# Strassen's scheme for the prompt's projection out of cross attention, with a sample product dealt out between its pieces, and the final squares one activation sooner

## The edit

The prompt's projection out is done by the same seven-product scheme as w_out, in four pairs of tiles: `out_product` on TensorE, the kept partial sums on ScalarE (`out_kept`), the additions on VectorE (`out_added`), the row mixtures on GpSimd, and four mixtures of the weights on VectorE (`out_sum`), sixteen pieces set into turns 3 to 8 of cross attention. G1 to G7 are the seven products; a pair's G4 and G3 follow G1 of the next pair. The first sample product (`sample_out(0, ...)`) is dealt out in four pieces around the last two prompt products, turns, routes and the affinities; the other three follow. The sample's additions, scalings and turns move to other rounds of the top-k. The two halves of w_xo are loaded earlier, and some buffers move; HT shares its place with OT. At the kernel's end, beside the last expert, the squares of the final norm start after activation 4 instead of 5, two per activation.

```diff
-        WXO = [at(40, KD, 512), at(100, KD, 512)]
-        HT = at(60, KD, T)
+        WXO = [at(76, KD, 512), at(40, KD, 512)]
+        XD1, XD2, XD4, XD3 = at(60, 4, 512), at(68, 4, 512), at(92, 4, 512), [at(kb, 512) for kb in (58, 116, 118, 192)]
+        XROWS = [[at(100 + 6 * b + 2 * i, 4, P) for i in range(3)] for b in range(2)]
+        XKEPT = [at(kb, 512) for kb in (56, 112, 114)]
+        HT = OT
...
+            sp.dma_start(WXO[0], blocked(a["w_xo"][0], 0, 512)).then_inc(sem["wx_in_0"], 16)
             sp.dma_start(WXV[1], blocked(a["w_xkv"][0], D + 512, 512)).then_inc(sem["wxv_in_1"], 16)
             sp.wait_ge(sem["vm_mm"], 8)
-            sp.dma_start(WXO[0], blocked(a["w_xo"][0], 0, 512)).then_inc(sem["wx_in_0"], 16)
-            sp.wait_ge(sem["xs_mm"], NT)
             sp.dma_start(WXO[1], blocked(a["w_xo"][0], 512, 512)).then_inc(sem["wx_in_1"], 16)
...
+            pool.wait_ge(sem["xs_mm"], NT)
+            for i in range(XPAIRS):
+                a1, a2, b1, b2 = (OT[:, k:k + 4, tiles[t]] for t in (2 * i, 2 * i + 1) for k in (0, 4))
+                s1, s2, s4 = XROWS[i % 2]
+                pool.wait_ge(sem["ot_ready"], 2 * XORDER.index(2 * i + 1) + 2)
+                if i >= 2:
+                    pool.wait_ge(sem["xo2_mm"], xo_done(i - 2, G3))
...
-            def cross_project_out(q):
-
-                t, n = XO_JOBS[q]
-                wait(f"wx_in_{n}", 16)
-                wait("ot_ready", 2 * XORDER.index(t) + 2)
-                if q >= 4:
-                    wait("x2_ready", q - 3 if q < XO_PROMPT + 2 else q - 1)
-                product(PS[:, xo_bank(q), :], [(OT[:, k, tiles[t]], WXO[n][:, k, :]) for k in range(KD)]).then_inc(sem["xo2_mm"], 1)
+            XO_SUMS = 4 * KD + 4 + 4 * PAIRS
+
+            def out_product(i, which):
+
+                (a1, a2), (b1, b2) = ([OT[:, k:k + 4, tiles[t]] for k in (0, 4)] for t in (2 * i, 2 * i + 1))
+                s1, s2, s4 = XROWS[i % 2]
+                l, r, bank = {G1: (a1, WXO[0][:, 0:4, :], i % 2), G2: (a2, WXO[0][:, 4:KD, :], 2), G3: (s4, WXO[1][:, 4:KD, :], 3),
+                              G4: (b2, XD4, i % 2), G5: (s1, XD1, 3), G6: (s2, XD2, i % 2), G7: (b1, XD3, i % 2)}[which]
+                if which == G1:
+                    if i == 0:
+                        wait("wx_in_0", 16)
+                    wait("ot_ready", 2 * XORDER.index(2 * i + 1) + 2)
+                    if i >= 2:
+                        wait("x2_ready", x2_done(i - 2, C21))
+                if which == G2 and i:
+                    wait("x2_ready", x2_done(i - 1, C11))
+                if which == G5 and i:
+                    wait("x2_ready", x2_done(i - 1, C12))
+                if which == G6:
+                    wait("pool_sums", XO_SUMS + 4 * (i + 1))
+                    wait("wo_kept", 3 * (PAIRS + i) + 1)
+                    if i == 0:
+                        wait("wx_in_1", 16)
+                        wait("act_sums", 32)
+                if which == G7:
+                    wait("wo_kept", 3 * (PAIRS + i) + 2)
+                if which == G4:
+                    wait("wo_kept", 3 * (PAIRS + i) + 3)
+                if which == G3:
+                    wait("x2_ready", x2_done(i, C22))
+                for k in range(4):
+                    last = pe.matmul(PS[:, bank, :], l[:, k, :], r[k] if which == G7 else r[:, k, :],
+                                     start=(k == 0 and which in (G1, G2, G5)), stop=(k == 3),
+                                     skip_group_check=which in (G3, G4, G6, G7))
+                last.then_inc(sem["xo2_mm"], 1)
+
+            def sample_out(j, ks):
+
+                t, n = NTP + j // 2, j % 2
+                if ks[0] == 0:
+                    if j == 0:
+                        wait("ot_ready", 2 * NTS)
+                    wait("x2_ready", x2_done(XPAIRS - 2, C21) if j == 0 else x2_done(XPAIRS - 1, C21) if j == 1 else 4 * XPAIRS + j - 1)
+                for k in ks:
+                    last = pe.matmul(PS[:, j % 2, :], OT[:, k, tiles[t]], WXO[n][:, k, :], start=(k == 0), stop=(k == KD - 1))
+                if ks[-1] == KD - 1:
+                    last.then_inc(sem["xo2_mm"], 1)
...
                 if i == NT - 1:
-                    cross_project_out(0)
+                    out_product(0, G1)
                 cross_turn(i)
-            cross_project_out(1)
+            out_product(0, G2)
             cross_values(NT - 1)
...
-            for q in range(2, XO_PROMPT):
-                cross_project_out(q)
-                if q in X2_AT:
-                    turn_rows(N_FFN + X2_AT.index(q))
-                if q - 1 in X2_AT:
-                    route(X2_AT.index(q - 1))
+            for i in range(XPAIRS):
+                if i:
+                    out_product(i, G1)
+                    out_product(i - 1, G4)
+                    out_product(i - 1, G3)
+                    out_product(i, G2)
+                out_product(i, G6)
+                if i:
+                    turn_rows(N_FFN + 2 * i - 2)
+                out_product(i, G5)
+                if i:
+                    turn_rows(N_FFN + 2 * i - 1)
+                out_product(i, G7)
+                if i:
+                    route(2 * i - 2)
+                    route(2 * i - 1)
+            sample_out(0, range(2))
+            out_product(XPAIRS - 1, G3)
+            out_product(XPAIRS - 1, G4)
+            turn_rows(N_FFN + NTP - 2)
+            sample_out(0, range(2, 4))
             turn_rows(N_FFN + NTP - 1)
+            route(NTP - 2)
             route(NTP - 1)
+            sample_out(0, range(4, KD - 1))
             wait("aff_ready", 1)
             for m in range(NTP // 2):
                 last = pe.transpose(PS[0:2 * NE, 2, m * P:(m + 1) * P],
                                     LG[:, 2 * m:2 * m + 2, :].rearrange("p h e -> p (h e)"), ident[:, :])
             last.then_inc(sem["aff_tr"], 1)
-
-            for q in range(XO_PROMPT, 2 * NT):
-                cross_project_out(q)
-                if q == X2_AT[NTP]:
-                    turn_rows(N_FFN + NTP)
-            route(NTP)
-            turn_rows(N_FFN + NT - 1)
-            route(NT - 1)
+            sample_out(0, range(KD - 1, KD))
+            sample_out(1, range(KD))
+            sample_out(2, range(KD))
+            sample_out(3, range(KD))
+            for t in range(NTP, NT):
+                turn_rows(N_FFN + t)
+                route(t)
...
+            def out_kept(i, n, which):
+
+                act.wait_ge(sem["xo2_mm"], xo_done(i, which))
+                if i:
+                    act.wait_ge(sem["x2_ready"], x2_done(i - 1, (C11, C12, C22)[n]))
+                act.copy(XKEPT[n], PS[:, i % 2, :]).then_inc(sem["wo_kept"], 1)
+
+            def out_normed(t):
+                act.wait_ge(sem["x2_ready"], x2_tile(t))
                 normed(N_FFN + t, X[:, t, :])
-                if t == NTP - 1:
-                    act.wait_ge(sem["rt_low"], 1)
-                    act.activation(LG[:, 0:NTP, :], LG[:, 0:NTP, :], ACT.Exp).then_inc(sem["rt_exp"], 1)
+
+            for i in range(XPAIRS):
+                out_kept(i, 0, G1)
+                if i:
+                    out_normed(2 * i - 2)
+                out_kept(i, 1, G6)
+                if i:
+                    out_normed(2 * i - 1)
+                out_kept(i, 2, G7)
+            out_normed(NTP - 2)
+            out_normed(NTP - 1)
+            act.wait_ge(sem["rt_low"], 1)
+            act.activation(LG[:, 0:NTP, :], LG[:, 0:NTP, :], ACT.Exp).then_inc(sem["rt_exp"], 1)
+            out_normed(NTP)
+            out_normed(NTP + 1)
...
-                if f >= 5:
-                    fin_square(2 * f - 10)
-                    fin_square(2 * f - 9)
-            for t in range(6, NT):
+                if f >= 4:
+                    fin_square(2 * f - 8)
+                    fin_square(2 * f - 7)
+            for t in range(8, NT):
...
+            def out_sum(n):
+
+                kind, k = n // 4, n % 4
+                b11, b12, b21, b22 = WXO[0][:, k, :], WXO[1][:, k, :], WXO[0][:, 4 + k, :], WXO[1][:, 4 + k, :]
+                out, l, r = ((XD1[:, k, :], b12, b11), (XD2[:, k, :], b22, XD1[:, k, :]),
+                             (XD4[:, k, :], b21, XD2[:, k, :]), (XD3[k], b22, b12))[kind]
+                if n == 0:
+                    dve.wait_ge(sem["wx_in_0"], 16)
+                    dve.wait_ge(sem["wx_in_1"], 16)
+                acts.wait()
+                acts.inc(dve.tensor_tensor(out, l, r, ALU.subtract))
...
+                if 3 <= i < 9:
+                    for n in range(3 * (i - 3), min(3 * (i - 2), 16)):
+                        out_sum(n)
...
+            def out_added(i, which):
+
+                t, n = 2 * i + (which in (C21, C22)), int(which in (C12, C22))
+                bank = {C11: 2, C12: 3, C21: i % 2, C22: 3}[which]
+                dve.wait_ge(sem["xo2_mm"], xo_done(i, {C11: G2, C12: G3, C21: G4, C22: G5}[which]))
```

(110 more changed lines are left out.)

## The program it belongs to

```python
def cross_attention(h, mem, wq, wkv, wo):              # B = 1, D = 1024, 256 memory rows, 4 heads
    q = (h @ wq).reshape(B, L, X_HEADS, X_HEAD_DIM)
    kv = (mem @ wkv).reshape(B, M, 2, X_HEADS, X_HEAD_DIM)
    s = jnp.einsum('bqhd,bkhd->bhqk', q, kv[:, :, 0]) * (X_HEAD_DIM ** -0.5)
    p = jax.nn.softmax(s, axis=-1)
    o = jnp.einsum('bhqk,bkhd->bqhd', p, kv[:, :, 1]).reshape(B, L, D_MODEL)
    return o @ wo                                      # the projection that the change touches
# in the layer, on 1024 prompt rows and 256 sample rows, all float32:
    x = x + (gated branches) @ w_out
    x = x + cross_attention(rmsnorm(x), rmsnorm(mem), w_xq, w_xkv, w_xo)
    x = x + expert_choice_ffn(rmsnorm(x), ...)         # 16 experts; each takes its top-k rows by a router
    return rmsnorm(x, norm_final)
```

## Baseline

| | |
|---|---|
| Median of 3 runs (lowest to highest) | 2757.78 us (2757.66 to 2758.76) |
| The profiled execution: its own time, its span | 2767.26 us, 2765.5 us |
| Granted TensorE clock, mean of the span | 0.983 |
| PE (TensorE matmul) busy | 2659.2 us (96%) |
| DVE (VectorE) busy | 858.6 us (31%) |
| ACT (ScalarE) busy | 411.3 us (15%) |
| POOL (GpSimd) busy | 228.9 us (8%) |
| Chain that ended last | PE 89%, DVE 8%, ACT 1%, issue 1% |

### Its profile

One profiled execution on the slowest core, in us unless ns is written; L12 is line 12 of the kernel. 1 busy time (PEld: TensorE's weight loads), 2 busy tenths in 40 slices (PEclk: granted clock), 3 DMA queues, 4 the chain that ended last, 5 costly groups with the idle time before them and its releaser, 6 DMA issues.

```text
span 2765.5 us, 29876 instructions
## 1 busy us (share of the span) xinstructions
PE 2659.2 (96%) x12412; PEld 1788.4 (65%) x12412; DVE 858.6 (31%) x1484; ACT 411.3 (15%) x934; POOL 228.9 (8%) x254
## 2 busy tenths in 40 slices
PE   7999899999989999999999999977999999999997
PEld 4554454466657777765455485546888788788876
DVE  5556733166773111145200042262111111111112
ACT  3120000144551111102100031110000000000002
POOL 0220100000001010042000000000100110010001
PEclk9999999999999999999999999988999999999999
DMA  4110211000011010041111001127787787778776
GB/s 155 31 50 7 89 48 31 0 11 6 1 31 39 23 46 23 23 167 31 46 46 30 31 31 61 76 107 270 241 277 250 240 273 268 261 233 274 248 250 243
DMA packets 189938, 315.78 MB, mean 114 GB/s; under 512 B 6122, under 2 KB 69951, under 8 KB 189216
## 3 DMA queue, kind: packets, MB, share of 16 engines
q1 hardware_dynamic: 181952, 292.87, 30.9%
q0 software_dynamic: 7904, 21.76, 3.1%
HBM read 288.40 MB, written 26.21 MB: 114 GB/s over the span
## 4 chain that ended last, share of the span: by engine, by line
PE 89%; DVE 8%; ACT 1%; issue 1%; DMA 0%; POOL 0%; POOLq 0%; DVEq 0%; ACTq 0%; SPq 0%
PE banks L716 64%; PE banks L998 9%; PE banks L897 5%; PE banks L1087 4%; PE banks L917 2%; PE banks L1292 2%; DVE arena L1790 2%; PE banks L932 1%; PE banks L732 1%; PE banks L1262 1%; DVE arena L1647 0%; DVE arena L2144 0%; DVE arena L2250 0%; DVE arena L2147 0%; DVE att L1890 0%
## 5 line engine op out<-in xcount | busy, mean ns | idle before, releaser
L716 PE MATMUL banks<-arena 128*128 128x160 f32 (+3 forms) x8390 | 1899.8, 387 | 23.4 <-ACT arena L1363 8.2
L716 PEld LDWEIGHTS banks<-arena 128*128 128x128 f32 x8390 | 1307.7, 191 | 609.9 <-issue 553.2
L998 PE MATMUL banks<-arena 128*128 128x320 f32 x896 | 243.5, 433 | 2.6 <-DVE arena L1926 2.1
L998 PEld LDWEIGHTS banks<-arena 128*128 128x128 f32 x896 | 169.7, 190 | 72.5 <-issue 2.3
L2215 DVE TENSOR_TENSOR arena<-arena,banks 128x160 f32<-128x160 f32 x128 | 41.1, 321 | 521.1 <-ACT arena L1574 488.7
L615 POOL TENSOR_TENSOR arena<-arena 128x512 f32<-128x512 f32 (+1 forms) x56 | 87.2, 1569 | 884.8 <-DMA arena<-in_w_br_hyena 758.3
L1574 ACT ACTIVATE arena<-banks 128x160 f32<-128x160 f32 x120 | 36.5, 304 | 773.2 <-PE banks L716 773.2
L897 PE MATMUL banks<-arena 128*128 128x512 f32 (+1 forms) x384 | 144.6, 527 | 2.5 <-DVE arena L1830 2.5
L1087 PE MATMUL banks<-arena 128*128 128x512 f32 x280 | 122.6, 593 | 0.7 <-ACT arena L1503 0.7
L1890 DVE TENSOR_REDUCE att<-banks 128x1 f32<-128x1024 f32 (+1 forms) x80 | 81.4, 1059 | 129.7 <-PE banks L917 129.6
L897 PEld LDWEIGHTS banks<-arena 128*128 128x128 f32 x384 | 71.4, 192 | 56.6 <-issue 53.6
(11 more groups left out here) (233 smaller groups left out, 1420.7 us busy)
## 6 DMA issues: line engine op xcount, KB each, us to landing
arena<-in_w_exp_gate SPq DMA_DIRECT2D x32, 2048.0 KB, 8.0
arena<-in_w_exp_up SPq DMA_DIRECT2D x32, 2048.0 KB, 12.9
arena<-in_w_exp_down SPq DMA_DIRECT2D x32, 2048.0 KB, 17.8
arena<-in_w_in SPq DMA_DIRECT2D x36, 512.0 KB, 4.1
arena<-in_x_prompt SPq DMA_DIRECT2D x8, 1024.0 KB, 7.8
residual_rows<-arena SPq DMA_DIRECT2D x10, 512.0 KB, 2.6
normed_rows<-arena SPq DMA_DIRECT2D x10, 512.0 KB, 2.6
arena<-residual_rows SPq DMA_DIRECT2D x5, 1024.0 KB, 15.0
```

Source lines behind the costliest of these rows:

```text
L716: last = pe.matmul(out, l, r, start=(n == 0), stop=(n == len(pairs) - 1))
L998: last = pe.matmul(PS[:, 3 * (g % 2) + bank, 0:GN], l[:, k, :], r[:, k, :], start=(k == 0 and which in (G1, G2, G5)), stop=(k == 3), skip_ ...
```

## On the chip

The edit hardly moved the run time (-0.42%).

| | before | changed |
|---|---|---|
| median of 7 runs (lowest to highest) | 2758.38 us (2757.66 to 2762.25) | 2748.58 us (2747.94 to 2750.86) |
| the profiled execution: its own time, its span | 2767.26 us, 2765.5 us | 2748.56 us, 2746.8 us |

The ratio is 0.9958, with a 95% interval of 0.9949 to 0.9968: 9.8 us less, where 15.4 us less was forecast, and 0.6 us above the upper end of the range. The median before lies 0.6 us above the 2757.78 us that the forecast counted from.

What follows compares the result with a forecast made beforehand. TensorE was taken to set the time from the end of cross attention to the projection's last prompt tile. Terms: -13.8 - 1.7 - 2.4 + 0.5 + 1.3 + 0.7 = -15.4, so 2742.4 us, range 2738.5 to 2748.

Steps and rivals of the forecast that it cites:

- The half products save 13.8 us, all of it on the path: Prompt projection on TensorE: 32 half products become 28, 4 x 3.44 = 13.8 us less, full gain expected as in w_out's order.
- The sample piece ahead of the affinity transposes costs 0.7 us: Before the affinity transposes: the piece of the sample product placed there was forecast to add 0.7 us.
- VectorE drifts by 0.5 us: Cross attention: 16 added sums of about 0.7 us exceed VectorE's idle time per turn; it nearly recovers, costing 0.5 us.
- GpSimd holds one multiply for 1.3 us: From the last scores: GpSimd's sums may slow one VectorE multiply by 1.3 us, just where TensorE waits for it.
- The last routing product comes a round earlier, 1.7 us: Before the slots' transposes, which it held up: its input comes a top-k round earlier, saving about 1.7 us.
- Two squares fewer at the end, 2.4 us: Kernel's end: two squares of 1.15 us leave ScalarE's chain, saving 2.4 us with their gaps.
- The way to no gain: Each pair: GpSimd holds VectorE's additions, TensorE waits some 3.5 us, later gains lost too: 2758 us; within 0.2% given 0.05.

## Looking back

### Why the prediction was right in direction and too large in size

The forecast was 15.4 us less; measured were 9.8 us less (2758.38 to 2748.58 us, ratio 0.9958, interval 0.9949 to 0.9968), 0.6 us above the range of 2738.5 to 2748 us. The main cause of the gain is the 28 half products in place of 32. The main cause of the shortfall is TensorE's granted clock: the stage of the projection took 137.70 us at a mean clock of 0.95, and 131.43 us at 1.00 once three of the routing products were moved. The new order does the routing products of two tiles back to back, and behind such pairs the clock fell to the 1.2 GHz level while the half products and sample pieces ran.

- **The half products save 13.8 us, all of it on the path.** This is the step that failed, in its size: the stage shrank from 144.70 to 137.70 us, 7.0 us. The count of work and the overlap were right: eight half products in a row, ahead of the first pair of routing products, took 27.47 us, 3.43 each, and TensorE had no gaps until the norms of the last two tiles. What the forecast left out is that its order was not wholly that of w_out, the earlier projection with the same scheme: it holds pairs of routing products, each 32 matmul instructions of 16 columns, 3.5 us long. With the routing products of tiles 1, 3 and 5 moved behind the next piece of work and nothing else changed, the clock stayed at 1.00 and the stage took 131.43 us, 13.3 us less than before. Of the 6.3 us between the two orders, 5.1 lie at the second and third pair; 1.2 lie in the pair of the last two tiles, which was not moved. With the full products of the old kernel, and its routing products paired, the clock fell behind two of three pairs and each product there took 8.6 us instead of 6.9. So the pairing costs the time, with the scheme or without it.
- **What the records show of the clock.** In the changed kernel TensorE was busy in the records for 4.01 of 4.01 us of a pair of routing products, and the next 3.60 us ran at a clock of 0.50, the 1.2 GHz level. So the clock fell during and after matmuls of 16 columns, with no gap in the records. The Trainium skill says, in "TensorE: Matmul & The Clock Gate", section "What's actually happening", that how busy the engine has lately been decides between its two levels, 1.2 and 2.4 GHz. The trace agrees on the two levels, but the busy share of the records did not foretell this fall: it was full ahead of it. Behind single routing products between wide ones the clock stayed at 1.00, before the change (135.02 us up to the last product of the prompt) and with the products apart.
- **The sample piece ahead of the affinity transposes costs 0.7 us.** It cost 2.2 us: the stretch from the last routing product to the top-k grew from 3.01 to 5.25 us. It stands behind the last pair of routing products, and its six matmuls took 4.78 us at a mean clock of 0.57. It also ran at a low clock (4.84 us for the stretch) with the earlier pairs taken apart. That the pair is the cause here is not shown: TensorE had also waited 1.8 us for VectorE just before it, and in the kernel before, after such waits, the single last routing product ran at a clock of 0.50 as well (3.6 us).
- **VectorE drifts by 0.5 us, and GpSimd holds one multiply for 1.3 us.** Too dear: the stretch from the last product of the memory's values to the second-last tile's values took 75.29 us instead of 75.19. VectorE ran its sixteen weight sums (about 0.7 us each) in the idle time it had, and the multiply grew by 0.1 us only. The additions of kept sums, when they fell into GpSimd's sums, did grow from 0.69 to 1.50 us, once in each of two pairs, but hidden behind TensorE's work. The Trainium skill, "SBUF — State Buffer", section "SBUF: two separate sides", has VectorE instructions with two SBUF inputs and GpSimd instructions shut each other out; the 1.50 us agrees with it. GpSimd's instructions here, 128x512, lasted about 1.5 us (5.96 us for four); the addition of 4.02 us, on which the forecast built, ran beside its 128x2048 instructions of 4.6 us each, in the projection w_out.
- **The last routing product comes a round earlier, 1.7 us.** It gave about 2.1 us, which no run of its own isolates: the stretch from the top-k's first copy to the slots' turn went from 46.59 to 44.46 us. The product itself still took 3.60 us at a clock of 0.50, and still stands ahead of the transposes.
- **Two squares fewer at the end, 2.4 us.** The end took 31.95 us instead of 34.43; with the squares late again it took 34.36.
- **The way to no gain**, TensorE waiting 3.5 us per pair for VectorE held by GpSimd, did not come: TensorE had no gap at any of the first three pairs.

Sum of the stretches: -7.0 + 0.1 + 2.2 - 2.1 - 2.5 = -9.3 us, which is the gain within its interval. The half products gave 6.8 us too little and the sample piece cost 1.5 us too much; by luck 2.2 us of this came back, as 1.7 us of the forecast costs on VectorE did not come and the last two savings gave 0.5 us more. Left open: why the clock never fell behind the first of the three pairs, in any of the four profiled executions that had them, why the last pair's own products were faster once the earlier pairs were taken apart, and whether the 2.2 us ahead of the top-k could be had back by another filler, which was not tried.

### What to carry to other kernels

Where TensorE is the limit and never waits, a saving counted in matmuls is only worth its time if the clock holds, so look at the granted clock of each stretch and not at the busy share alone. In this kernel the narrow products (16 columns, 16 instructions for a tile) were better dealt out singly between wide ones. Two in a row cost up to 3.5 us (the third pair and the two pieces behind it took 12.1 us, where 8.6 would do at full clock), as much as a half product left out saves. When a scheme is copied from a stage that works, what stands between its pieces has to be compared too.

### What was not expected of the hardware

The granted clock fell to 0.50 with TensorE busy in every record, behind 32 matmuls of 16 columns in 3.5 to 4.0 us, and it did so in the second and third pair but not in the first. The first 20 us of the first expert's products ran at a mean clock of 0.93 in two executions of the changed kernel and of 0.85 in both with three routing products moved; the difference is worth 1.5 us. It does not follow that order alone, as an execution with the changed kernel's order and only the final squares late had 0.85 too. What decides it is open.
